# Reading late rows of the routed experts back as pairs and tile by tile, with three of the last pairs summed by TensorE

### Which function is being tuned?

```
# 64 experts, 8 chosen for each token, expert width 256
def expert(acc, xs):
    wg, wu, wd, g = xs
    h = silu(t @ wg) * (t @ wu)
    return acc + g[:, None] * (h @ wd), None
routed, _ = lax.scan(expert, zeros_like(t), (w_e_gate, w_e_up, w_e_down, gates.T))
shared = (silu(t @ w_s_gate) * (t @ w_s_up)) @ w_s_down
h = layer_norm(ALPHA * h + (routed + shared), ln2_g, ln2_b)
```

### Which lines change?

Rows 4 and 5 of each tile, read by eight separate 512 KB DMAs before, are read by four pairs of 1024 KB. `load_rows` is issued in another order and at other places. Before: rows 4 of tiles 2 and 3, then of 0 and 1; rows 5 of the four tiles; after the last scatter the pairs 6 of the four tiles. Now: pairs 4 of tiles 0 and 1 once the scatter before the last has landed; after the last scatter pairs 6 of tiles 0 and 1, and then pairs 4 and 6 of tile 2 and pairs 4 and 6 of tile 3. The bytes read are the same. VectorE adds pair 4 of tile 2 whole and nothing of tile 3's row 4; TensorE sums pair 6 of tile 2 and pairs 4 and 6 of tile 3, where it summed row 5 and pair 6 of each. Its shared-expert products of both tiles now stand ahead of all these sums, and VectorE's `late_h(3)` stands behind its first late pair.

```diff
--- before.py
+++ after.py
@@ -149,15 +149,13 @@
 
         PAIR_AT = {(0, 0): 28672, (0, 2): 38144, (1, 0): 0, (1, 2): 2048,
                    (2, 0): 28672, (2, 2): 38144, (3, 0): 6144, (3, 2): 6144 + 2048,
-                   (0, 6): 12288 + 2048, (1, 6): 12288 + 4096, (2, 6): 18432, (3, 6): 18432 + 2048}
-        ROW_AT = {(0, 4): 4096, (1, 4): 4096 + 1024, (2, 4): 38144 + 2048, (3, 4): 0,
-                  (0, 5): 6144 + 4096, (1, 5): 6144 + 5120, (2, 5): 12288, (3, 5): 12288 + 1024}
+                   (0, 4): 4096, (1, 4): 10240, (2, 4): 12288, (3, 4): 18432 + 2048,
+                   (0, 6): 12288 + 2048, (1, 6): 12288 + 4096, (2, 6): 18432, (3, 6): 31360}
         z_at = [at(start, DM) for start in (28672, 6144 + 2048, 28672, 6144)]
         ws_gu_2 = at(22528, 2, KD, DE)
         ws_dn_2 = at(22528 + 4096, 2, DM)
         hT_2 = at(42240, 2, KD, P)
         y_in = {key: at(start, 2, DM) for key, start in PAIR_AT.items()}
-        y_in |= {key: at(start, 1, DM) for key, start in ROW_AT.items()}
 
         ident = sb("ident", [P, P])
         ones = sb("ones", [P, P])
@@ -220,7 +218,7 @@
             res_v lnv_v lns_a lnn_v st_h hT_a hT_v rl_a sh_si sh_h sh_t sh_y pos_m nch_ready link_v
             link_p lb_v lb_a place_v idxm slot_r idx_v turn_p xg_clear xt_m ht_a ro_sel
             xt_e gu_m si_a h_v ht_m dn_m y_a y_v fin_v tail_m mean2_v sq2_a rs2_v fin_h out_st""".split()
-        names += [f"y_ld{t}{k}" for t in range(NT) for k in (0, 2, 4, 5, 6)]
+        names += [f"y_ld{t}{k}" for t in range(NT) for k in (0, 2, 4, 6)]
         S = {n: sem(n) for n in names}
         W_GU = [sem(f"ld_gu{s}") for s in range(len(SLOT_AT))]
         W_DN = [sem(f"ld_dn{s}") for s in range(len(SLOT_AT))]
@@ -483,8 +481,7 @@
 
             def load_rows(t, k):
 
-                rows = 2 if (t, k) in PAIR_AT else 1
-                sp.dma_start(y_in[t, k], y_v8[t][:, k:k + rows]).then_inc(S[f"y_ld{t}{k}"], 16)
+                sp.dma_start(y_in[t, k], y_v8[t][:, k:k + 2]).then_inc(S[f"y_ld{t}{k}"], 16)
 
             def early_rows(i0, n):
 
@@ -536,24 +533,18 @@
 
             stored = sp.snap(n_end * 32 + 32)
             sp.wait_ge(Y_ST[0], stored)
-            load_rows(2, 4)
-            sp.wait_ge(S["early_v"], 3)
-            load_rows(3, 4)
-            sp.wait_ge(S["dn_m"], 4 * i_end + 16)
+            sp.wait_ge(Y_ST[1], stored)
+            sp.wait_ge(S["dn_m"], 4 * i_end + 20)
             load_rows(0, 4)
             load_rows(1, 4)
 
-            sp.wait_ge(S["dn_m"], 4 * i_end + 20)
-            sp.wait_ge(Y_ST[1], stored)
-            load_rows(0, 5)
-            load_rows(1, 5)
             sp.wait_ge(S["gu_m"], 4 * i_end + 24)
-            load_rows(2, 5)
-            load_rows(3, 5)
-
             sp.wait_ge(S["dn_m"], 4 * i_end + 24)
             sp.wait_ge(Y_ST[2], stored)
-            for t in range(NT):
+            load_rows(0, 6)
+            load_rows(1, 6)
+            for t in (2, 3):
+                load_rows(t, 4)
                 load_rows(t, 6)
             for t in range(NT - 1):
                 sp.wait_ge(S["fin_h"], 2 * t + 2)
@@ -1357,7 +1348,7 @@
 
                 dve.wait_ge(S[f"y_ld{t}{k}"], 16)
                 o = y_in[2, 0][:, 0] if (t, k) in ((2, 0), (2, 2)) else acc[:, t]
-                for j in range(2 if (t, k) in PAIR_AT else 1):
+                for j in range(2):
                     if (t, k, j) == (2, 0, 0):
                         continue
                     if (t, k, j) == (3, 0, 0):
@@ -1465,19 +1456,16 @@
             dve.wait_ge(S["late_m"], 1)
             link(v.scalar_tensor_tensor(acc[:, 2], acc[:, 2], ALPHA, y_in[2, 0][:, 0], ALU.mult, ALU.add))
             add_rows(0, 4)
+            late_h(3)
             add_rows(1, 4)
-            add_rows(0, 5)
-            late_h(3)
-            add_rows(1, 5)
             add_rows(0, 6)
             less_mean(0)
             centred(0)
-            add_rows(2, 4)
+            add_rows(1, 6)
             finished(0)
-            add_rows(1, 6)
             less_mean(1)
             centred(1)
-            add_rows(3, 4)
+            add_rows(2, 4)
             finished(1)
             with_sums(2)
             centred(2)
@@ -1915,11 +1903,15 @@
                     for k in range(2):
                         m(ps[:, TAIL_BANKS[t][half], :], heT[:, t - 2, k * P:(k + 1) * P],
                           ws_dn_2[:, k, half * 512:(half + 1) * 512], start=k == 0, stop=False)
-                for k, j in ((5, 0), (6, 0), (6, 1)):
+
+            def late_pairs(t, pairs):
+
+                for k in pairs:
                     pe.wait_ge(S[f"y_ld{t}{k}"], 16)
-                    for half in range(2):
-                        last = m(ps[:, TAIL_BANKS[t][half], :], ident[:], y_in[t, k][:, j, half * 512:(half + 1) * 512],
-                                 start=False, stop=j == 1)
+                    for j in range(2):
+                        for half in range(2):
+                            last = m(ps[:, TAIL_BANKS[t][half], :], ident[:],
+                                     y_in[t, k][:, j, half * 512:(half + 1) * 512], start=False, stop=k + j == 7)
                 last.then_inc(S["tail_m"], 1)
 
             pe.wait_ge(S["xt_e"], i0 + ROUNDS)
@@ -1936,6 +1928,8 @@
             pe.wait_ge(S["ld_sdn"], 32)
             late_down(2)
             late_down(3)
+            late_pairs(2, (6,))
+            late_pairs(3, (4, 6))
 
 
 # ---- launch: one core; inputs and outputs as the reference has them
```

### What does the profiler show before the change?

The page is one execution under the profiler, slowest core; times in us unless marked ns, Lnnn a source line. Parts: engine busy times, 40 slices in busy tenths (PEclk is TensorE's granted clock), DMA queues, the critical chain, the costliest instruction groups (busy, mean ns, idle before and its releaser), DMA issues.

```text
span 1009.2 us, 17383 instructions
## 1 busy us (share of the span) xinstructions
PE 951.2 (94%) x6758; PEld 422.8 (42%) x6758; DVE 371.2 (37%) x951; ACT 235.1 (23%) x470; POOL 134.4 (13%) x153
## 2 busy tenths in 40 slices
PE   7999999988999989999999998998998999998985
PEld 4444488753456533333333332333332433332332
DVE  1057895485363752222221111211211221110468
ACT  1224712353231111111211111211211221111112
POOL 3000321010000101111121110210210121110000
PEclk9999999989999989999999998999998999999998
DMA  8014123026003878999999999999999999999982
GB/s 296 1 42 168 54 72 125 1 84 260 1 1 139 327 287 322 405 384 412 400 392 411 386 395 371 383 392 386 388 398 371 382 395 416 397 394 417 368 358 121
DMA packets 60809, 285.15 MB, mean 283 GB/s; under 512 B 9920, under 2 KB 20416, under 8 KB 33888
## 3 DMA queue, kind: packets, MB, share of 16 engines
q1 hardware_dynamic: 46656, 250.90, 62.5%
q0 software_dynamic: 14112, 33.68, 8.7%
HBM read 271.96 MB, written 29.36 MB: 299 GB/s over the span
## 4 chain that ended last, share of the span: by engine, by line
PE 65%; DMA 21%; DVE 9%; issue 2%; ACT 1%; SPq 1%; DVEq 0%; POOLq 0%; ACTq 0%
PE ps L1824 25%; DMA arena<-in_w_e_up 15%; PE ps L1847 12%; PE ps L1675 6%; PE ps L1508 5%; PE ps L1593 4%; PE ps L1809 3%; DMA arena<-in_w_e_down 2%; DMA arena<-y_rows 2%; DVE arena L1028 2%; DVE top L1026 2%; DMA arena<-in_w_in 1%; PE ps L1645 1%; PE ps L1655 1%; PE ps L1921 1%
## 5 line engine op out<-in xcount | busy, mean ns | idle before, releaser
L1824 PE MATMUL ps<-arena 128*32 128x512 f32 x3072 | 350.6, 609 | 17.8 <-DMA arena<-in_w_e_up 16.7
L690 ACT ACTIVATE arena<-ps 128x512 f32<-128x512 f32 (+5 forms) x260 | 139.4, 575 | 291.7 <-PE ps L1847 148.5
L1824 PEld LDWEIGHTS ps<-arena 128*32 128x32 f32 x3072 | 96.1, 112 | 229.9 <-issue 210.0
L1847 PE MATMUL ps<-arena 128*32 128x512 f32 x1536 | 173.6, 592 | 0.9 <-DMA arena<-in_w_e_down 0.9
L1317 DVE SCALAR_TENSOR_TENSOR arena<-ps,slot_v,arena 128x256 f32<-128x256 f32 x48 | 23.2, 484 | 302.5 <-ACT arena L889 302.5
L661 POOL DMA_INDIRECT y_rows<-arena,idx_s x48 | 48.6, 1013 | 472.3 <-DVE arena L1324 472.3
L1847 PEld LDWEIGHTS ps<-arena 128*32 128x32 f32 x1536 | 49.6, 110 | 114.9 <-issue 114.9
L889 ACT ACTIVATE arena<-ps 128x256 f32<-128x256 f32 x48 | 18.4, 384 | 324.0 <-PE ps L1824 324.0
L1508 PE MATMUL ps<-arena 128*128 128x512 f32 x176 | 78.5, 603 | 2.9 <-DMA arena<-in_w_in 2.9
L1324 DVE COPY arena<-ps 128x512 f32<-128x512 f32 x48 | 33.2, 692 | 120.6 <-PE ps L1847 120.6
L1809 PEld LDWEIGHTS ps<-ident,arena 128*128 128x128 f32 x384 | 46.5, 194 | 42.4 <-issue 38.9
(11 more groups left out here) (268 smaller groups left out, 721.3 us busy)
## 6 DMA issues: line engine op xcount, KB each, us to landing
arena<-in_w_e_gate SPq DMA_DIRECT2D x64, 1024.0 KB, 10.0
arena<-in_w_e_up SPq DMA_DIRECT2D x64, 1024.0 KB, 22.2
arena<-in_w_e_down SPq DMA_DIRECT2D x64, 1024.0 KB, 21.8
arena<-y_rows SPq DMA_DIRECT2D x12, 1024.0 KB, 20.0
arena<-in_w_in SPq DMA_DIRECT2D x8, 1024.0 KB, 5.2
arena<-in_w_out SPq DMA_DIRECT2D x2, 2048.0 KB, 9.4
arena<-y_rows SPq DMA_DIRECT2D x8, 512.0 KB, 16.3
arena<-in_x SPq DMA_DIRECT2D x4, 512.0 KB, 5.2
```

Source lines behind the costliest of these rows:

```text
L690: return a.activation(o, i, ACT.Copy)
L1824: last = m(ps[c * QUAD:(c + 1) * QUAD, 2 + i2(r), :], xgT[:, i2(r), k * P + c * QUAD:k * P + (c + 1) * QUAD], w[:, :, k], start=k == 0, st ...
L1847: last = m(ps[c * QUAD:(c + 1) * QUAD, 5 + half, :], heT_x[:, i2(r), k * P + c * QUAD:k * P + (c + 1) * QUAD], w[:, k, half * 512:(half + ...
```

### What were the times without the change?

| what | value |
|---|---|
| time, median of 3 | 1014.12 us (1013.74 to 1015.01) |
| time of the profiled execution | 1010.93 us |
| its span | 1009.2 us |
| PE busy | 951.2 us (94%) |
| DVE busy | 371.2 us (37%) |
| ACT busy | 235.1 us (23%) |
| reads of `y_rows`, pairs | 12 of 1024 KB, median 20.0 us from issue to landing |
| reads of `y_rows`, single rows | 8 of 512 KB, median 16.3 us from issue to landing |

### Did it help?

The edit saved 0.57% of the run time.

| what | before | after |
|---|---|---|
| time, median of 6 executions each | 1014.57 us | 1007.32 us (1006.86 to 1011.20) |
| ratio | | 0.9943, 95% interval 0.9925 to 0.9961 |
| ratio again, in a second comparison, 12 executions against 35 | | 0.9954, 95% interval 0.9934 to 0.9974 |
| time of the profiled execution | 1010.93 us | 1007.25 us |
| its span | 1009.2 us | 1005.5 us |

The account below looks back on a forecast made before the run. Reads of the routed rows and TensorE behind them were taken to set the end; pair 6 of tile 2 at 986 us plus 10.3 us of products ends at 996.3 instead of 1000.28, minus 4.0 us: 1010.0 us, range 1007.2 to 1012.8.

Parts of the forecast that it names:

- The reads are one queue in order of issue: Reads behind the shared down weights: land in issue order at 2.6 us a MB, pair 6 of tile 2 at 986 us.
- The strongest way to a slower kernel: Reads after the last scatter: 6 MB cost what three cost before, 17.91 us; kernel about 1023 us; slower had chance 0.04.
- VectorE comes to pair 6 of tile 0 some 5 us sooner: VectorE's late additions: pair 6 of tile 0 lands at 978 instead of 983.1 us, with as much work left behind it.
- TensorE's shared products of tile 3 leave the chain: TensorE's end: 3.4 us of shared products done before 986; twelve products of 0.86 us remain, ending at 996.3 instead of 1000.28.
- The step ahead of them: Before TensorE's shared products of tile 3: VectorE's late_h(3) comes at about 975, not 978, so TensorE's idle 4.59 us shrinks.
- The sum, minus 4.0 us: Whole kernel: TensorE's end moves from 1000.28 to 996.3 us, with VectorE ready about 1 us before it.

### Why was the prediction right?

The main cause: two chains of almost equal length led to the last tile, and the change shortened both. TensorE's sums were done 26.7 us behind the landing of the last scatter instead of 31.2, and VectorE was ready at 25.6 us (996.75 - 1.22 = 995.53 less 969.93) instead of 31.1. With a chain left long the gain is gone: the changed kernel with only TensorE's old order took 1014.06 us (its sums done at 31.6 us, VectorE ready at 25.2), the kernel before with only TensorE's new order 1013.58 (sums done at 27.9 us, VectorE ready at 30.6), the changed kernel with only the old order of the reads 1014.72 (VectorE ready at 30.5 us, and the sums late too, at 32.1); the kernel before took 1014.32 and the changed one 1008.89 on the same chip.

- **The reads are one queue in order of issue, 2.6 us a MB, and 6 MB instead of 4 behind the last scatter do no harm.** This held. The forecast had pair 6 of tile 2 (its rows 6 and 7), the sixth MB behind the shared expert's down weights, at 986 us; it was used at 986.04. That the agreement is so close is partly chance: those weights landed 1.0 us later than before (970.85 instead of 969.8), and the rate was 2.5 us a MB instead of 2.6. In the second profile the pair was used 15.7 us behind the last scatter, in the first 16.1. The strongest way to a slower kernel, the 17.91 us to the third read taken as the cost of three MB and doubled for six, would have given about 1023 us. Those 17.91 us were mostly backlog: pair 6 of tile 2, now fourth behind the scatter instead of third, took 14.67 us from issue to landing. The Trainium skill (DMA: Bandwidth & Descriptors, Queues, rings and completion order) says that on each DMA engine the descriptors, the pieces of a transfer, are consumed in the order of the queue's ring; this trace agrees with it by the 2.5 us a MB at which pair 4 of tile 0 (973.40 us, one MB) and pair 6 of tile 2 (986.04 us, six MB) followed the down weights of 970.85 us.
- **VectorE comes to pair 6 of tile 0 some 5 us sooner.** It came at 978.7 instead of 983.11 us, 4.4 us sooner on the clock of the trace and 5.2 us sooner behind the last scatter (8.8 against 14.0). The step was right. What counts for it is the place in the queue: with the same pairs but this one fifth instead of third, VectorE waited 4.92 us for it and was ready 4.9 us later (30.5 us behind the scatter instead of 25.6).
- **TensorE's shared products of tile 3 leave the chain; twelve products, 10.3 us, remain.** The step ahead of them held too: VectorE's `late_h(3)` came at 975.92 us (forecast 975, before 978.10), and TensorE's idle time for it fell from 4.59 to 1.57 us. The twelve products took 10.58 us and ended at 996.62 us (forecast 996.3). TensorE set the end and VectorE waited 1.22 us for it (forecast about 1 us).
- **The sum, minus 4.0 us, and the forecast of 1010.0 us.** From the last scatter on, the two profiles of the changed kernel have minus 4.5 and minus 3.2 us. The first comparison has minus 5.8 us by its ratio and minus 7.3 us by the medians, the second minus 4.7 and minus 5.4 us. The first median, 1007.32 us, is only 0.1 us inside the lower end of the range (1007.2 us); that it is inside is in part luck, and what it has beyond the minus 4.5 us of its profile is not explained by any run.
- **What the prediction left out: TensorE's granted clock behind its wait.** It priced every product at 0.86 us. In the second profile of the changed kernel, and with the pairs read as rows, the same twelve products took 12.3 and 12.2 us, because the granted clock was at half for the first of them (0.50 and 0.66 on average from 984 to 987 us). The profile before had shown this already: behind TensorE's idle 4.59 us, eight entries took 5.30 us instead of about 3.5. That makes part of the gain uncertain by 1.7 us from one execution to the next. The forecast was not spoiled by it, because 1.7 us is less than half of the width of its range.

The same clock also made putting one order back dearer than the work that it moves. With TensorE's old order, 3.4 us of products were moved and the kernel took 5.2 us more; with the old order of the reads, VectorE's part was 3.7 us and it took 5.8 us more. Each also lengthened TensorE's wait, to 5.69 and 4.80 us, and the sums behind it then began at half clock, which cost about 2.0 and 2.8 us in the profiles.

### What carries over to other kernels?

Where two engines finish almost together, shortening one alone shows nothing in the time (here 0.7 of 3.3 us); follow both to the point where they meet before a change is dropped. With reads that queue in order, price a read by how many MB stand ahead of it since the last known landing, not by its time from issue to landing, and put first what the engine with the longest remaining work needs. Work that needs no late data belongs in front of the wait for it; here that also cut TensorE's wait from 5.69 to 2.3 us, and what the clock cost behind it from 2.0 us to between 0 and 1.7 us.

### What did the runs show of the hardware?

The granted clock falls to half after waits of TensorE that are as short as 2.3 us, but not each time. The windows of the changed kernel's first profile and then of its second one (busy times of PE, PEld, DVE, ACT, POOL, then the granted clock):

```profile
982.00:984.00 2.00, 1.77 (x5) 0.46 (x3) 1.97 (x2) 1.98 (x3) 0.00 (x0) 1.00 1.02 430
984.00:987.00 3.00, 0.96 (x3) 0.49 (x3) 2.90 (x7) 0.32 (x2) 0.00 (x0) 1.00 1.01 426
987.00:990.00 3.00, 3.00 (x8) 1.33 (x7) 2.90 (x4) 1.54 (x3) 0.00 (x0) 1.00 0.69 285
```

```profile
982.00:984.00 2.00, 0.43 (x1) 0.30 (x2) 1.93 (x5) 0.00 (x0) 0.00 (x0) 0.96 1.01 426
984.00:987.00 3.00, 3.00 (x5) 1.09 (x4) 2.93 (x4) 1.54 (x3) 0.00 (x0) 0.50 0.99 418
987.00:990.00 3.00, 3.00 (x8) 1.37 (x7) 2.90 (x6) 0.00 (x0) 0.00 (x0) 0.96 0.31 126
```

The sums of the second profile:

```profile
983.57 12.26 PE L1913 MATMUL ps<-arena,ident 128*128 128x512 f32 x24 [2.31 <-DMA arena<-y_rows]
```

The wait was 2.27 us in the first and 2.31 us in the second. In the first the sums run eight entries in 3 us at clock 1.00 (2.4 GHz), in the second five entries in 3 us at 0.50 (1.2 GHz), and the sums take 12.28 instead of 10.58 us. After the longer wait of 4.80 us with the old order of the reads, the clock is low for longer:

```profile
990.00:993.00 3.00, 1.68 (x2) 0.84 (x3) 2.90 (x5) 1.94 (x4) 0.00 (x0) 0.53 0.45 188
993.00:996.00 3.00, 3.00 (x5) 1.26 (x4) 2.90 (x6) 1.29 (x3) 0.00 (x0) 0.50 0.20 79
996.00:999.00 3.00, 3.00 (x7) 1.23 (x7) 2.90 (x4) 0.25 (x1) 0.00 (x0) 0.83 0.24 96
```

The Trainium skill (TensorE: Matmul & The Clock Gate, HAM oscillation — how this bites in real kernels) describes a wait for a DMA that sends the array back to its lower clock, so that the products behind it start cold. These windows agree, with 1.7 us lost in twelve products after 2.31 us and 2.8 us (13.39 against 10.58) after 4.80 us; that the same wait of 2.3 us cost nothing in another execution shows that its length alone doesn't decide. With the wait cut to 0.27 us by two products in front of it whose results nobody reads, the clock stayed at 1.00 and the sums took 10.58 us, in one profile.

The kernel before has the same behind an idle time of 4.59 us:

```profile
978.91 5.30 PE L1916 MATMUL ps<-arena 128*128 128x512 f32 x8
```

```profile
980.00:985.00 5.00, 5.00 (x10) 2.06 (x9) 1.85 (x2) 0.00 (x0) 0.00 (x0) 0.73 0.70 295
```

Eight entries took 5.30 us at a granted clock of 0.73 on average; the same eight for tile 3, behind no wait, took 3.60 us.
